# Attention of a decoder step: probabilities transposed in two PSUM banks, cached keys in one, and the first W_o tile in the decode banks

## The chip, the cores and the metric

The kernel runs on one core of one Trainium2 chip. The metric is device time in microseconds (us): the median of several executions of the whole program. On the core, TensorE (PE) multiplies and transposes into PSUM (8 banks of 512 float32 numbers for each of the 128 partitions), and VectorE (DVE), ScalarE (ACT) and GpSimd (POOL) work beside it. Each engine takes its own instructions strictly in the order in which they are written; semaphores tie the engines together. SyncE (SP) issues nearly all DMAs, in its own written order.

## What is computed

One decoder layer with forgetting attention, for a prompt of 512 new tokens and for 8 sample sequences of 4 new tokens each that see 1024 cached tokens. Sizes: model width 2048, 16 query heads and 4 key/value heads of 128, cache pages of 128 tokens, MLP width 8192, all float32.

```
xp, xs = rms_norm(hp, attn_norm[i]), rms_norm(hs, attn_norm[i])
qp, kp, vp = project_qkv(xp, w_qkv[i], q_norm[i], k_norm[i])          # the same for xs
k_all = concatenate([gather_past(cache_k[i], page_table), ks_])      # 8 pages a sequence
v_all = concatenate([gather_past(cache_v[i], page_table), vs])
mix_p = fox_attention(qp, kp, vp, c_p, c_p, 0, 128)                  # softmax(q k / sqrt(128) + c[t] - c[s]), causal
mix_s = fox_attention(qs, k_all, v_all, c_s[:, past:], c_s, past, 4)
hp = hp + mix_p @ w_o[i]                                             # the same for hs
hp = hp + square(relu(rms_norm(hp, mlp_norm[i]) @ w_up[i])) @ w_down[i]
```

## The kernel before

All 544 tokens go through as columns. The program is a row of stages: norm and QKV projection, attention (about 363 to 583 us of the profiled span), W_o, and the MLP's up and down projections. The matmuls of the large stages split a float32 operand in a high and a low part (`w_hi`, `w_lo`, `act_hi`, `act_lo`).

**Slots.** Attention is a row of 68 slots, u = 0 to 67, written out by Python on every engine. The prompt has 64 units (16 heads by 4 query tiles of 128); unit u has t + 1 key tiles, where t = u mod 4. Below, "slot 14" is one pass of the loop `for u in range(NU + VALUE_LAG)` on each engine. In slot u PE runs

1. `scores(u)`: unit u's scores, two matmul records of up to 512 columns, in bank 0 or 1. It waits for `biased` of unit u - 2.
2. `score_seq(b)` in the slots where a sample sequence b has all its keys (SEQ_SLOT: 7, 14, 20, 27, 33, 40, 46, 53). It writes banks 6 and 7.
3. `turn_page(n)` for the cached key pages of this slot (four 128x128 transposes each). Page n has slot 1 + 13n // 16, so that a slot has one page or two: two in the slots 1, 5, 9, then 14, 18, 22, then 27, 31, 35, then 40, 44, 48. They take the banks 2 and 3 in turns.
4. `turn_out(b)`, then `turn_probs(u - 3)`: t + 1 transposes of unit u - 3's probabilities, in bank 4.
5. `values(u - 4)`: unit u - 4's products of values with the transposed probabilities, in bank 5.
6. For a sample sequence, 3 slots after its SEQ_SLOT, `turn_sprob(b)`, and 4 slots after it `s_values(b)` (line 2182 first, then 2185 and 2189), in banks 6 and 7.
7. From slot 60 on, `mixed_chunk(c)`: the first W_o tile, chunk by chunk. It accumulates in `acc(1)`, which is the banks 2 and 3.

**Who empties the banks.** The even pages are copied to `kcT` by ACT (line 964, after `exps(u)`, line 940, in the slot), the odd ones by DVE (line 1514, after `logits(u)`, lines 1491 and 1498, and before `s_logits(b)`, line 1529, in the slot). `s_maxima(b)` (line 1536) follows a slot later on DVE, `s_exps(b)` (line 969) on ACT two slots after SEQ_SLOT, before `take_pT`. ACT copies the transposed probabilities to `pT` (`take_pT`, line 950), in slot u after its key copy. DVE inverts the row sums (line 1506), POOL multiplies the probabilities with them (line 806).

**Waits that matter.** `turn_page(n)` waits for the copy of page n - 2. `turn_probs(x)` waits for the `pT` copy of unit x - 1, and `values(x - 1)`, right behind it, for the same copy. SP issues the load of page p of the next sequence (line 511) after page p of this one was transposed; behind it in SP's order stand the stores of the new keys and values, the loads of `c_dec` (line 527) and of `c_row` (line 504). After attention SP waits for the last `values`, then loads the next W_o weights.

Of the kernel before, what the change touches and what calls it, by code (L numbers as in the profile page):

```python
# [12 lines left out]
P = 128  # L13
# [3 lines left out]
def fox_layer(nc, x_prompt, x_sample, cache_k, cache_v, cache_logf, page_table, attn_norm, w_qkv, q_norm,  # L17
              k_norm, w_fgate, b_fgate, w_o, mlp_norm, w_up, w_down,
              y_prompt, y_sample, nk_prompt, nv_prompt, nf_prompt, nk_sample, nv_sample, nf_sample):
    _, SEQ, D = x_prompt.shape  # L20
    NB, DS, _ = x_sample.shape
    _, NPOOL, PAGE, NKV, HD = cache_k.shape
    NH = cache_logf.shape[3]
    NPG = page_table.shape[1]
# [8 lines left out]
    UC = 8  # L33
# [15 lines left out]
    with ExitStack() as ctx:  # L49
        def sem(name):  # L50
            return ctx.enter_context(nc.semaphore(name))
# [5 lines left out]
        def at(name, shape, dt, offset=None):  # L57
            n = 4
            for s in shape[1:]:
                n *= s  # L60
            if offset is None:
                offset = top[0]
                top[0] += -(-n // 64) * 64
            return nc.alloc_sbuf_tensor_at(name, shape, dt, offset=offset), offset, offset + n
# [6 lines left out]
        act_hi, act_at, _ = at("act_hi", [P, KC, T], F32R)  # L71
        act_lo, _, act_end = at("act_lo", [P, KC, T], F32R)
# [3 lines left out]
        w_hi, w_hi_at, _ = at("w_hi", [P, 2, UC, P], F32R)  # L76
        w_lo, w_lo_at, w_lo_end = at("w_lo", [P, 2, UC, P], F32R)
# [3 lines left out]
        ident, _, _ = at("ident", [P, P], F32)  # L81
# [108 lines left out]
        ps = ctx.enter_context(nc.psum_tensor("ps", [P, 8, 512], F32))  # L190
# [2 lines left out]
        u_rows = nc.dram_tensor("u_rows", [DFF // P // 2, P, 7, HALF], F32).ap()  # L193
        c_cache = nc.dram_tensor("c_cache", [NB, NH, NPG, PAGE], F32).ap()

        SCORE_BANK, PAGE_BANK, PT_BANK, OUT_BANK, SEQ_BANK = 0, 2, 4, 5, 6

        def row_of(n):
            return c_row[:, n % 2] if n < LATE // QT else late_row[:, n % 2]
# [1 line left out]
        def probs_of(u):  # L201
            return probs[:, u % NPS] if u < LATE else late_probs[:, u % NPS]

        def pT_of(u):
            return pT[:, u % 2] if u < LATE else late_pT[:, u % 2]

        def unit_of(u):
            return u // QT, u % QT, (u % QT + 1) * P
# [14 lines left out]
        def pages_of(slot):  # L223
            return [n for n in range(NB * NPG) if PAGE_SLOT[n] == slot]

        def seq_at(slot, lag):
            return [b for b in range(NB) if SEQ_SLOT[b] + lag == slot]
# [4 lines left out]
        def acc(slot, rows=P):  # L232
            return ps[0:rows, 2 * slot:2 * slot + 2, 0:HALF]
# [22 lines left out]
        acc_free = [sem("acc_free0"), sem("acc_free1")]  # L256
# [9 lines left out]
        head_std = sem("head_std")  # L266
# [21 lines left out]
        pT_made = sem("pT_made")  # L288
# [5 lines left out]
        kcT_act = sem("kcT_act")  # L294
        kcT_dve = sem("kcT_dve")
# [19 lines left out]
        s_out = sem("s_out")  # L315
# [35 lines left out]
        T_V, T_K, T_Q, T_O = 1, 5, 9, 25  # L351
        NQ = DFF // (2 * P)
        LAST = KC - 4
# [59 lines left out]
            return 5 * v + kind + 1  # L413

        def o_acc(m):
            return acc((2, 3, 0, 1)[m - LAST]) if m >= LAST else acc((T_O + m) % 2)

        def o_unit(m, half):
            return U_O + 2 * m + half if m < LAST else U_O + 2 * LAST + 4 * half + m - LAST
# [10 lines left out]
        def k_slot(p):  # L430
            return k_low[:, p, :] if p < 4 else k_high[:, p - 4, :]
# [416 lines left out]
        def _(act):  # L848
# [95 lines left out]
            def take_pT(u):  # L944

                n, t, w = unit_of(u)
                act.wait_ge(p_turned, u + 1)
                if u >= 2:
                    act.wait_ge(pv_done, u - 1)
                nc.scalar.copy(pT_of(u)[:, 0:w], ps[:, PT_BANK, 0:w]).then_inc(pT_made, 1)  # L950

            def take_out(h):
                act.wait_ge(pv_done, 2 * h + 2)
# [355 lines left out]
        def _(dve):  # L1309
# [198 lines left out]
            def take_kT(n):  # L1508

                b, p = n // NPG, n % NPG  # L1510
                dve.wait_ge(k_turned, n + 1)
                if p % 4 == 1 and b:
                    dve.wait_ge(half_scored, 2 * b + p // 4 - 1)
                nc.vector.tensor_copy(kcT[:, p // 4, :, (p % 4) * P:(p % 4 + 1) * P],
                                      ps[:, PAGE_BANK + 1, :].rearrange("p (g n) -> p g n", g=NKV)).then_inc(kcT_dve, 1)

            def s_biases(b):

# [446 lines left out]
        def _(pe):  # L1965
# [4 lines left out]
            for c in range(KC):  # L1970
# [4 lines left out]
                for t, (t0, n) in enumerate(token_tiles):  # L1975
                    o = 2048 + 1024 * (c % 2) + t0
                    ins = pe.transpose(psf[:, o:o + n], x_tok[0:n, t, c * P:(c + 1) * P], ident[0:n, 0:n])
# [8 lines left out]
            def chunk(out, wh, wl, h, l, start, stop):  # L1986

                for a in range(2):
                    cols = slice(a * HALF, (a + 1) * HALF)
                    pe.matmul(out[:, a, :], wh, l[:, cols], start=start, stop=False)  # L1990
                    pe.matmul(out[:, a, :], wh, h[:, cols], start=False, stop=False)  # L1991
                for a in range(2):
                    cols = slice(a * HALF, (a + 1) * HALF)
                    ins = pe.matmul(out[:, a, :], wl, h[:, cols], start=False, stop=stop)  # L1994
                return ins
# [45 lines left out]
            for i in range(NKV // 2):  # L2041
                for k in range(2):
                    u, t = U_V + 2 * k, T_V + k
# [27 lines left out]
            for b in range(NB):  # L2071
                ins = pe.matmul(psf[:, 3072 + b * PAGE:3072 + (b + 1) * PAGE],
                                lf_page[:, b * NPG:(b + 1) * NPG, :].rearrange("p n h -> p (n h)"), tri[:],
                                start=True, stop=True)
# [42 lines left out]
            def turn_probs(u):  # L2117
                n, t, w = unit_of(u)
                pe.wait_ge(normed, u + 1)
                if u == 0:  # L2120
                    pe.wait_ge(head_std, NKV + NH)
                else:
                    pe.wait_ge(pT_made, u)
                for j in range(t + 1):
                    ins = pe.transpose(ps[:, PT_BANK, j * P:(j + 1) * P], probs_of(u)[:, j * P:(j + 1) * P], ident[:])  # L2125
                ins.then_inc(p_turned, 1)

            def values(u):
                n, t, w = unit_of(u)
                g = n // GRP  # L2130
                if u == 0:
                    pe.wait_ge(kv_act, 2)
                    pe.wait_ge(kv_dve, 2)
                pe.wait_ge(pT_made, u + 1)
                if u >= 2:
                    pe.wait_ge(out_evac, u // 2)
                for j in range(t + 1):
                    ins = pe.matmul(ps[:, OUT_BANK, (u % 2) * P:(u % 2 + 1) * P], v_tok[:, j, g * P:(g + 1) * P],  # L2138
                                    pT_of(u)[:, j * P:(j + 1) * P], start=j == 0, stop=j == t)
                ins.then_inc(pv_done, 1)  # L2140


            def turn_page(n):

                b, p = n // NPG, n % NPG
                if n == 0:
                    pe.wait_ge(acc_free[1], T_O // 2)
                if n >= 2:
                    pe.wait_ge(kcT_dve if n % 2 else kcT_act, n // 2)
                pe.wait_ge(page_loaded[p], 16 * (b + 1))  # L2150
                for g in range(NKV):
                    ins = pe.transpose(ps[:, PAGE_BANK + n % 2, g * P:(g + 1) * P], k_slot(p)[:, g * P:(g + 1) * P], ident[:])
                ins.then_inc(k_turned, 1)

            def score_seq(b):
# [37 lines left out]
            def turn_out(b):  # L2193
                pe.wait_ge(s_scaled, b + 1)
                pe.transpose(ps[:, SEQ_BANK + 1, 0:P], s_outr[:], ident[:]).then_inc(s_outT, 1)


            def mixed_chunk(c):

                if c == 0:  # L2200
                    pe.wait_ge(acc_free[T_O % 2], T_O // 2)
                if c % UC == 0:
                    pe.wait_ge(w_lo_made, U_O + c // UC + 1)
                pe.wait_ge(mix_lo, c + 1)
                k = (U_O + c // UC) % 2
                ins = chunk(acc(T_O % 2), w_hi[:, k, c % UC, :], w_lo[:, k, c % UC, :], act_hi[:, c, :], act_lo[:, c, :],
                            c == 0, c == KC - 1)
                if c % UC == UC - 1:
                    ins.then_inc(unit_used, 1)
# [4 lines left out]
            for u in range(NU + VALUE_LAG):  # L2214
                if u < NU:
                    scores(u)
                for b in seq_at(u, 0):
                    score_seq(b)
                if u < 3:
                    for n in range(5 + 2 * u, min(7 + 2 * u, 10)):  # L2220
                        turn_kv(n)
                for n in pages_of(u):
                    turn_page(n)
                for b in seq_at(u, 5):
                    turn_out(b)
                if u >= TURN_LAG and u - TURN_LAG < NU:
                    turn_probs(u - TURN_LAG)
                if u >= VALUE_LAG:
                    values(u - VALUE_LAG)
                for b in seq_at(u, 3):  # L2230
                    turn_sprob(b)
                for b in seq_at(u, 4):
                    s_values(b)
                for c in range(KC - 1):
                    if MIXED_SLOT[c] + 1 == u:
                        mixed_chunk(c)
# [6 lines left out]
            with pe.Fori(1, LAST // 2) as i:  # L2243
                for k in range(2):
                    u, t = U_O + 2 * k, T_O + k
# [3 lines left out]
            for half in range(2):  # L2249
                for m in range(LAST, KC):  # L2250
# [4 lines left out]
                    u = o_unit(m, half)  # L2255
# [136 lines left out]
```

## Time and profile before

| | |
|---|---|
| time, median of 3 runs | 2172.47 us (2171.1 to 2176.3) |
| the profiled execution's own time | 2175.96 us |
| its span, first to last instruction | 2174.1 us |
| PE busy | 2097.3 us, 96% |
| DVE busy | 1589.6 us, 73% |
| ACT busy | 1033.8 us, 48% |
| mean granted TensorE clock | 0.990 |

The profiled execution took 1.9 us more than its span, and 3.5 us more than the median. PE is the engine to read: what matters in a stretch is how long PE stood idle in it, what ended that idle time, and at which clock it worked.

### The profile page before, as it was taken

How to read it: one execution, taken by the hardware profiler on the slowest of the kernel's cores; microseconds unless marked ns; L12 is line 12 of the kernel's file. 1: busy time of each engine (PE TensorE's matmuls, PEld its weight loads, DVE VectorE, ACT ScalarE, POOL GpSimd, SP SyncE). 2: the span in 40 equal slices, each digit the busy share in tenths (PEclk: the TensorE clock that was granted, in tenths of full speed). 3: DMA queues.
4: the chain of work that ended last, by engine and by line, in shares of the span. 5: the costliest groups of instructions: out<-in, count | busy, mean ns of one | idle time of the engine just before them, and what ended most of it. 6: DMA issues, size and time to landing. Idle time of an engine off the chain costs nothing.

```text
span 2174.1 us, 43250 instructions
## 1 busy us (share of the span) xinstructions
PE 2097.3 (96%) x16713; PEld 2039.7 (94%) x16713; DVE 1589.6 (73%) x2525; ACT 1033.8 (48%) x1955; POOL 205.1 (9%) x241
## 2 busy tenths in 40 slices
PE   6999998899799989999999999997999999999999
PEld 5999998676799989999999999997999999999999
DVE  6456666455433498888888888888888888888876
ACT  4232333455523355555555555555555555555554
POOL 5410001444201040000000000000000000000000
PEclk9999999999999999999999999999999999999999
DMA  4333323875232226454554645475555554545553
GB/s 129 91 90 83 92 83 117 274 237 171 64 88 87 85 54 171 123 161 138 145 154 129 170 117 166 133 227 168 165 144 154 143 145 142 151 141 144 163 167 104
DMA packets 461856, 299.52 MB, mean 138 GB/s; under 512 B 21953, under 2 KB 439361, under 8 KB 461713
## 3 DMA queue, kind: packets, MB, share of 16 engines
q1 hardware_dynamic: 459376, 296.63, 47.5%
q0 software_dynamic: 2336, 1.05, 0.4%
q8 instruction: 81, 1.33, 0.3%
q14 instruction: 63, 0.51, 0.1%
HBM read 259.16 MB, written 38.47 MB: 137 GB/s over the span
## 4 chain that ended last, share of the span: by engine, by line
PE 87%; DVE 5%; ACT 2%; DMA 2%; SPq 2%; issue 2%; POOL 1%; POOLq 0%; ACTq 0%; DVEq 0%
PE ps L2269 10%; PE ps L2272 10%; PE ps L2271 10%; PE ps L2331 10%; PE ps L2333 9%; PE ps L2332 9%; PE ps L1990 7%; PE ps L1991 7%; PE ps L1994 7%; DMA d_raw<-u_rows 1%; PE ps L2114 1%; PE ps L2138 1%; POOL tmp_c L777 1%; PE ps L2185 1%; PE ps L2125 1%
## 5 line engine op out<-in xcount | busy, mean ns | idle before, releaser
L2331 PE MATMUL ps<-d_fac,w_hi 128*128 128x272 f32 x1792 | 523.3, 292 | 13.5 <-ACT c_buf L1214 6.7
L2333 PE MATMUL ps<-d_fac,w_lo 128*128 128x272 f32 x1792 | 519.0, 290 | 0.0
L2332 PE MATMUL ps<-d_fac,w_hi 128*128 128x272 f32 x1792 | 517.0, 289 | 0.0
L1990 PE MATMUL ps<-act_lo,w_hi 128*128 128x272 f32 x1312 | 359.1, 291 | 10.5 <-DVE w_lo L1313 8.5
L1991 PE MATMUL ps<-act_hi,w_hi 128*128 128x272 f32 x1312 | 356.9, 290 | 0.0
L2331 PEld LDWEIGHTS ps<-d_fac,w_hi 128*128 128x128 f32 x1792 | 338.0, 189 | 16.8 <-ACT c_buf L1214 6.9
L2332 PEld LDWEIGHTS ps<-d_fac,w_hi 128*128 128x128 f32 x1792 | 338.5, 189 | 0.0
L2333 PEld LDWEIGHTS ps<-d_fac,w_lo 128*128 128x128 f32 x1792 | 337.8, 188 | 0.0
L1994 PE MATMUL ps<-act_hi,w_lo 128*128 128x272 f32 x1312 | 274.0, 290 | 0.0
L1990 PEld LDWEIGHTS ps<-act_lo,w_hi 128*128 128x128 f32 x1312 | 249.8, 190 | 11.5 <-issue 7.7
L1991 PEld LDWEIGHTS ps<-act_hi,w_hi 128*128 128x128 f32 x1312 | 249.6, 190 | 0.0
L1313 DVE TENSOR_TENSOR w_lo<-w_raw,w_hi 128x1024 fp32r<-128x1024 f32 x82 | 101.5, 1238 | 193.4 <-ACT w_hi L854 193.2
L2269 PE MATMUL ps<-t_lo,w_hi 128*128 128x272 f32 x768 | 223.9, 292 | 4.9 <-issue 2.4
L2269 PE MATMUL ps<-b_lo,w_hi 128*128 128x272 f32 x768 | 223.3, 291 | 2.0 <-issue 2.0
L2272 PE MATMUL ps<-t_hi,w_lo 128*128 128x272 f32 x768 | 222.8, 290 | 0.0
L2272 PE MATMUL ps<-b_hi,w_lo 128*128 128x272 f32 x768 | 222.8, 290 | 0.0
L2271 PE MATMUL ps<-t_hi,w_hi 128*128 128x272 f32 x768 | 221.8, 289 | 0.0
L2271 PE MATMUL ps<-b_hi,w_hi 128*128 128x272 f32 x768 | 221.8, 289 | 0.0
L854 ACT CAST w_hi<-w_raw 128x1024 fp32r<-128x1024 f32 x82 | 86.0, 1049 | 268.9 <-PE ps L1994 265.2
L1994 PEld LDWEIGHTS ps<-act_hi,w_lo 128*128 128x128 f32 x1312 | 207.1, 190 | 0.0
L1081 ACT CAST w_hi<-s_sum 128x512 fp32r<-128x512 f32 x192 | 116.0, 621 | 140.3 <-PE ps L2272 72.8
L1081 ACT CAST w_hi<-w_raw 128x512 fp32r<-128x512 f32 x192 | 119.0, 622 | 110.3 <-PE ps L2272 107.2
(250 smaller groups left out, 4324.4 us busy)
## 6 DMA issues: line engine op xcount, KB each, us to landing
w_raw<-in_w_up SPq DMA_DIRECT2D x128, 512.0 KB, 5.6
w_raw<-in_w_down SPq DMA_DIRECT2D x100, 512.0 KB, 4.6
w_raw<-in_w_qkv SPq DMA_DIRECT2D x48, 512.0 KB, 3.8
u_rows<-t_buf SPq DMA_DIRECT2D x128, 136.0 KB, 4.4
d_raw<-u_rows SPq DMA_DIRECT2D x31, 544.0 KB, 3.9
w_raw<-in_w_o SPq DMA_DIRECT2D x32, 512.0 KB, 3.9
v_page<-in_cache_v SPq DMA_DIRECT2D x64, 256.0 KB, 5.4
d_raw<-u_rows SPq DMA_DIRECT2D x31, 408.0 KB, 5.2
```

The lines of the kernel that those rows point to most:

```text
L854: nc.scalar.copy(w_hi[:, k % 2], w_raw[:, k % 4]).then_inc(w_hi_made, 1)
L1081: nc.scalar.copy(w_half(w_hi, (QH * q + n) % 4), factor(n)).then_inc(a_hi, 1)
L1313: nc.vector.tensor_tensor(w_lo[:, k % 2], w_raw[:, k % 4], w_hi[:, k % 2], ALU.subtract).then_inc(w_lo_made, 1)
L1990: pe.matmul(out[:, a, :], wh, l[:, cols], start=start, stop=False)
L1991: pe.matmul(out[:, a, :], wh, h[:, cols], start=False, stop=False)
L1994: ins = pe.matmul(out[:, a, :], wl, h[:, cols], start=False, stop=stop)
L2269: pe.matmul(out, wh[:, c % 4], lo[:, c], start=start and c == 0, stop=False, skip_group_check=not start)
L2271: pe.matmul(out, wh[:, c % 4], hi[:, c], start=False, stop=False, skip_group_check=not start)
L2272: ins = pe.matmul(out, wl[:, c % 4], hi[:, c], start=False, stop=c == UC - 1, skip_group_check=not start)
L2331: pe.matmul(out, wh[:, c % 4], lo, start=start and c == 0, stop=False, skip_group_check=not start)
L2332: pe.matmul(out, wh[:, c % 4], hi, start=False, stop=False, skip_group_check=not start)
L2333: ins = pe.matmul(out, wl[:, c % 4], hi, start=False, stop=c == UC - 1, skip_group_check=not start)
```

## The change

Bank 4 goes to the cached keys' pages, alone; the transposed probabilities get the banks 2 and 3 and take turns in them. A page's transposes now wait for the copy of the page just before (ACT's for an odd page, DVE's for an even one). A unit's transposes wait for the `pT` copy of the unit two before. Where a slot has two pages, the second is turned after `values(u - 4)`. The first W_o tile accumulates in the banks 6 and 7, and its first chunk waits for the last sample sequence's output.

```diff
-        SCORE_BANK, PAGE_BANK, PT_BANK, OUT_BANK, SEQ_BANK = 0, 2, 4, 5, 6
+        SCORE_BANK, PT_BANK, PAGE_BANK, OUT_BANK, SEQ_BANK = 0, 2, 4, 5, 6
...
-            return acc((2, 3, 0, 1)[m - LAST]) if m >= LAST else acc((T_O + m) % 2)
+            return acc((2, 3, 0, 1)[m - LAST]) if m >= LAST else acc((T_O + m) % 2 if m else 3)
...
-                nc.scalar.copy(pT_of(u)[:, 0:w], ps[:, PT_BANK, 0:w]).then_inc(pT_made, 1)
+                nc.scalar.copy(pT_of(u)[:, 0:w], ps[:, PT_BANK + u % 2, 0:w]).then_inc(pT_made, 1)
...
-                                      ps[:, PAGE_BANK + 1, :].rearrange("p (g n) -> p g n", g=NKV)).then_inc(kcT_dve, 1)
+                                      ps[:, PAGE_BANK, :].rearrange("p (g n) -> p g n", g=NKV)).then_inc(kcT_dve, 1)
...
-                if u == 0:
-                    pe.wait_ge(head_std, NKV + NH)
+                if u < 2:
+                    pe.wait_ge(acc_free[1], T_O // 2)
                 else:
-                    pe.wait_ge(pT_made, u)
+                    pe.wait_ge(pT_made, u - 1)
...
-                    pe.wait_ge(acc_free[1], T_O // 2)
-                if n >= 2:
-                    pe.wait_ge(kcT_dve if n % 2 else kcT_act, n // 2)
+                    pe.wait_ge(head_std, NKV + NH)
+                else:
+                    pe.wait_ge(kcT_act if n % 2 else kcT_dve, (n + 1) // 2)
...
-                    pe.wait_ge(acc_free[T_O % 2], T_O // 2)
+                    pe.wait_ge(s_out, NB)
...
-                for n in pages_of(u):
+                for n in pages_of(u)[0:1]:
                     turn_page(n)
...
                 if u >= VALUE_LAG:
                     values(u - VALUE_LAG)
+                for n in pages_of(u)[1:]:
+                    turn_page(n)
```

The order of PE's instructions changes in the slots with two pages alone (in slot 1 nothing stands between the two); the orders of DVE, ACT and SP are the same. PE in slot 14, where sequence 1's scores (L2167) stand ahead of the pages 16 and 17, and the first of slot 15:

```order
 L2114 MATMUL ps<-kq 128x384
 L2167 MATMUL ps<-kcT,q_pack 32x512 x8
-L2152 MATMUL ps<-ident,k_low 128x128 x8
+L2152 MATMUL ps<-ident,k_low 128x128 x4
 L2125 MATMUL ps<-ident,probs 128x128 x4
 L2138 MATMUL ps<-pT,v_tok 128x128 x3
+L2152 MATMUL ps<-ident,k_low 128x128 x4
 L2114 MATMUL ps<-kq 128x512
```

Page 17, DVE's, has moved behind the transposes of unit 11 and the values of unit 10. PE in slot 31, where `s_values(3)` (L2182, L2185) ends the slot:

```order
 L2174 MATMUL ps<-ident,sprob 128x128 x8
 L2114 MATMUL ps<-kq 128x512
-L2152 MATMUL ps<-ident,k_high 128x128 x8
+L2152 MATMUL ps<-ident,k_high 128x128 x4
 L2125 MATMUL ps<-ident,probs 128x128
 L2138 MATMUL ps<-pT,v_tok 128x128 x4
+L2152 MATMUL ps<-ident,k_high 128x128 x4
 L2182 MATMUL ps<-ident,p_new 32x128
 L2185 MATMUL ps<-v_page,spT 32x128 x32
```

Page 38 now stands directly ahead of the sample sequence's value products. PE in slot 35 and the head of slot 36:

```order
 L2114 MATMUL ps<-kq 128x512
-L2152 MATMUL ps<-ident,k_low 128x128 x8
+L2152 MATMUL ps<-ident,k_low 128x128 x4
 L2125 MATMUL ps<-ident,probs 128x128
 L2138 MATMUL ps<-pT,v_tok 128x128 x4
+L2152 MATMUL ps<-ident,k_low 128x128 x4
 L2114 MATMUL ps<-kq 128x128
 L2152 MATMUL ps<-ident,k_high 128x128 x4
```

Page 43 now stands behind the values of unit 31 and ahead of the scores of unit 36.

## Rows read from the trace of the kernel before

**Rows 1.** The page: the span, and busy time by engine.
```profile
span 2174.1 us, 43250 instructions
PE 2097.3 (96%) x16713; PEld 2039.7 (94%) x16713; DVE 1589.6 (73%) x2525; ACT 1033.8 (48%) x1955; POOL 205.1 (9%) x241
```

**Rows 2.** Waits, 363 to 600 us: who waited for whom, us, times, longest.
```profile
PE ps L2125 <- ACT pT L950: 13.0, 12, 4.6
```

**Rows 3.** Groups by line and form, 363 to 585 us: the key copies.
```profile
L1514 DVE COPY kcT<-ps 128x512 f32<-128x512 f32 x32 | 22.0, 687 | 6.6 <-PE ps L2152 6.2
...
L964 ACT COPY kcT<-ps 128x512 f32<-128x512 f32 x32 | 18.2, 570 | 6.4 <-PE ps L2152 6.4
```

**Rows 4.** Timeline, slots 14 and 15: start, us, engine, line, operation.
```profile
413.74 1.09 PE L2152 MATMUL ps<-ident,k_low 128*128 128x128 f32 x8
...
414.43 0.59 ACT L964 COPY kcT<-ps 128x512 f32<-128x512 f32 x1 [0.80 <-PE ps L2152]
...
414.67 0.60 PE L2125 MATMUL ps<-ident,probs 128*128 128x128 f32 x4
...
414.87 0.69 DVE L1514 COPY kcT<-ps 128x512 f32<-128x512 f32 x1 [1.98 <-PE ps L2152]
...
415.48 1.21 DVE L1529 SCALAR_TENSOR_TENSOR sprob<-ps,c_dec 128x1024 f32<-128x1024 f32 x1
...
415.78 1.02 PE L2114 MATMUL ps<-kq 128*128 128x512 f32 x2
...
416.84 0.56 DVE L1491 CUSTOM_DVE_ANT_0 probs<-ps,c_row 128x384 f32<-128x384 f32 x1
```

**Rows 5.** Timeline, slot 17.
```profile
421.03 0.35 ACT L950 COPY pT<-ps 128x256 f32<-128x256 f32 x1
...
421.53 0.52 PE L2125 MATMUL ps<-ident,probs 128*128 128x128 f32 x3 [0.49 <-ACT pT L950]
```

**Rows 6.** Timeline, slots 35 and 36.
```profile
479.77 0.69 DVE L1514 COPY kcT<-ps 128x512 f32<-128x512 f32 x1
...
480.19 0.39 PE L2114 MATMUL ps<-kq 128*128 128x128 f32 x2
...
480.61 0.56 ACT L964 COPY kcT<-ps 128x512 f32<-128x512 f32 x1
481.08 1.15 ACT L969 ACTIVATE sprob<-sprob,s_nbias 128x1028 f32<-128x1028 f32 x1
...
482.89 0.46 PE L2138 MATMUL ps<-pT,v_tok 128*128 128x128 f32 x2
```

**Rows 7.** Timeline, slot 31.
```profile
466.69 0.69 DVE L1514 COPY kcT<-ps 128x512 f32<-128x512 f32 x1
...
467.49 0.27 PE L2182 MATMUL ps<-ident,p_new 128*32 128x128 f32 x1
```

**Rows 8.** Timeline, slot 42.
```profile
499.15 0.60 PE L2152 MATMUL ps<-ident,k_low 128*128 128x128 f32 x4
...
499.64 0.57 ACT L964 COPY kcT<-ps 128x512 f32<-128x512 f32 x1
...
501.19 0.83 PE L2138 MATMUL ps<-pT,v_tok 128*128 128x128 f32 x6
```

**Rows 9.** Timeline, slots 1 to 8: the start of attention.
```profile
373.25 0.66 PE L2152 MATMUL ps<-ident,k_low 128*128 128x128 f32 x4 [0.38 <-ACT kcT L964]
...
373.56 0.33 SPq L511 DMA_DIRECT2D k_low<-in_cache_k  x1
...
393.60 1.27 POOL L798 TENSOR_TENSOR c_diag<-c_row,causal 128x512 f32<-128x512 f32 x1 [12.44 <-DMA c_row<-c_rows]
```

**Rows 10.** Busy time by stretch: start:end, us, PE, PEld, DVE, ACT, POOL, PEclk, DMA share, GB/s.
```profile
520.00:523.00 3.00, 1.62 (x11) 0.98 (x9) 1.39 (x7) 2.15 (x6) 1.56 (x1) 1.00 0.97 173
523.00:526.00 3.00, 2.64 (x16) 2.67 (x17) 1.03 (x8) 1.68 (x6) 1.77 (x3) 0.71 0.87 328
526.00:528.00 2.00, 2.00 (x8) 1.29 (x8) 0.69 (x3) 1.28 (x2) 0.99 (x1) 0.58 0.06 22
```

More of the change, by code:

```diff
@@ L2119, in turn_probs @@
                 pe.wait_ge(normed, u + 1)
-                if u == 0:
-                    pe.wait_ge(head_std, NKV + NH)
+                if u < 2:
+                    pe.wait_ge(acc_free[1], T_O // 2)
                 else:
-                    pe.wait_ge(pT_made, u)
+                    pe.wait_ge(pT_made, u - 1)
                 for j in range(t + 1):
-                    ins = pe.transpose(ps[:, PT_BANK, j * P:(j + 1) * P], probs_of(u)[:, j * P:(j + 1) * P], ident[:])
+                    ins = pe.transpose(ps[:, PT_BANK + u % 2, j * P:(j + 1) * P], probs_of(u)[:, j * P:(j + 1) * P], ident[:])
                 ins.then_inc(p_turned, 1)
@@ L2146, in turn_page @@
                 if n == 0:
-                    pe.wait_ge(acc_free[1], T_O // 2)
-                if n >= 2:
-                    pe.wait_ge(kcT_dve if n % 2 else kcT_act, n // 2)
+                    pe.wait_ge(head_std, NKV + NH)
+                else:
+                    pe.wait_ge(kcT_act if n % 2 else kcT_dve, (n + 1) // 2)
                 pe.wait_ge(page_loaded[p], 16 * (b + 1))
                 for g in range(NKV):
-                    ins = pe.transpose(ps[:, PAGE_BANK + n % 2, g * P:(g + 1) * P], k_slot(p)[:, g * P:(g + 1) * P], ident[:])
+                    ins = pe.transpose(ps[:, PAGE_BANK, g * P:(g + 1) * P], k_slot(p)[:, g * P:(g + 1) * P], ident[:])
                 ins.then_inc(k_turned, 1)
@@ L2205, in mixed_chunk @@
                 k = (U_O + c // UC) % 2
-                ins = chunk(acc(T_O % 2), w_hi[:, k, c % UC, :], w_lo[:, k, c % UC, :], act_hi[:, c, :], act_lo[:, c, :],
+                ins = chunk(o_acc(0), w_hi[:, k, c % UC, :], w_lo[:, k, c % UC, :], act_hi[:, c, :], act_lo[:, c, :],
                             c == 0, c == KC - 1)
```

## The prediction, made before the changed kernel ran

> **What bounds the kernel now.** The page comes first: of a span of 2174.1 us PE is busy for 2097.3 [rows 1]. So only what keeps PE idle, or makes it work at a lower clock, can move the time. The change touches attention alone, some 190 us between 380 and 583 us. The table of waits for that stretch says what there is to win: PE waited 12 times, 13.0 us in all, to transpose probabilities until ACT had copied the ones before, 4.6 us of it at once [rows 2]. I then went through the timeline slot by slot at the places where these waits stand. They are not spread evenly: apart from the 4.6 us at the start they lie in the slots one to three after a sample sequence's scores, where DVE (long logits, row maximum) and ACT (long exponential) are late and PE catches up with them. Between those places PE is the late one. So I look for two things: what the second bank for the probabilities saves in the late slots, and what DVE and ACT, the late engines there, lose by the order of the second page.
>
> All terms are made against the profiled execution, whose own time is 2175.96 us, 3.5 us above the median of 2172.47. I add the sum to the median.
>
> **The probabilities' two banks.** Before, the transposes of unit x waited for the copy of unit x - 1, and the values of unit x - 1, right behind, wait for the same copy. The second bank therefore takes no copy off the path. It lets t + 1 transposes run ahead of the wait instead of after it. One transpose costs 0.11 us: eight for two pages from 413.74 to 414.67, then four up to the value products, which with them fill 414.67 to 415.78 [rows 4]. In slot 17 three transposes started at 421.53, after ACT's copy of 421.03 to 421.38 [rows 5]: now they lie under the copy and the values start 0.33 us earlier. Over the 12 waits, with one to four transposes each, that is 27 transposes, at most 3.0 us. The large wait gives at most 0.2 of its 4.6 us: it ends with a chain of DMAs (below), not with a bank.
>
> **The second page of a slot, after sequence scores (slots 14, 27, 40).** Here the page moved back is DVE's, and DVE cannot start the long logits of the sequence (line 1529) before it has copied that page: its copy stands ahead of them in its order, and they followed it without a gap, at 415.48 [rows 4]. In slot 14 page 17 was transposed right after page 16, 0.44 us into the pair. Now four transposes and six value records stand between, 414.67 to 415.78, or 1.1 us. The page starts 1.1 us later and so does DVE's copy, its logits, the next unit's logits (416.84), the row maximum, ACT's exponential and the copy that PE waits for in slot 17. The wait for ACT's copy of page 16 (414.43 + 0.57 = 415.0) is over by then. Slot 27 has 1.0 us of PE work between. Slot 40 has 0.44 us only, but the page must await ACT's copy, which ends about 1.26 us after the first page's start (415.0 - 413.74), so 0.8 us. Together 2.9 us on the path; the waits at its end give back three, four and one transposes, 0.9 us. **Term: +2.0.** Bounds: 0, if DVE had slack that the rows don't show, and 2.9.
>
> **The second page ahead of a sequence's value products (slots 18, 31, 44).** In slot 31 DVE copied the first page until 466.69 + 0.69 = 467.38, and PE began with the sequence's value step at 467.49 [rows 7]. Page 38 can now start only at 467.5 and takes 0.44 us, all of it new on PE, while the 0.44 saved ahead of it is spent waiting. In slot 18 the copy ends earlier and some 0.2 us are left; slot 44 is like slot 31. **+1.0** (0 to 1.3).
>
> **The second page in the slot of the exponential (slots 22, 35, 48, and 9).** In slot 35 ACT copied page 42 until 481.17; page 43 must wait for that, ends at 481.6, and DVE's copy, 0.69, ends at 482.4 where it was 480.46. Page 44 then waits for it, ends at 482.9, two transposes follow, and the values that started at 482.89 start at 483.2 [rows 6]. So 0.3 us there, the same in 48; in slot 22 the unit before is so wide that nothing is lost. Slot 9 comes right behind the long wait at the start, where every operation is late at once: between -0.3 and +1.5 by the same working; I take +0.3. **+0.9** (-0.3 to 2.1).
>
> **Single pages.** The new wait for the page just before ends ahead of one that PE had anyway. In slot 42 page 51 started at 499.15; now it waits for ACT's copy (to 500.2), takes 0.44, four transposes 0.44, and the values start at 501.1, where they started at 501.19 [rows 8]. With one or two transposes in the same place a loss of 0.1 or 0.2 stands instead. DVE's copies take 0.69 and ACT's 0.57 [rows 3], between pages that mostly lie over 1.3 us apart. **+0.2** (-0.3 to 1.5).
>
> **The start.** Page 1 stood right behind page 0; now it waits for ACT's copy of page 0, which released PE at 373.25 [rows 9]. SP's next key load was issued at 373.56 and waits for page 1, which is transposed at 373.8 at the earliest: +0.35, and again something at page 2. Behind that load SP issues without a pause the stores, `c_dec` and `c_row`, and POOL stood until 393.60 for that last one [rows 9]; the whole kernel goes on from there. PE and DVE themselves come some 3 us late to slot 7, which the long wait there covers; with that cover gone they would cost it all. **+0.5** (0 to 1.0; the load may land no later if it queues in any case).
>
> **The end.** From slot 53 on there are no pages, only the second bank's gain: five transposes in three waits. **-0.5** (0 to -0.6). The first W_o tile in the banks 6 and 7 costs nothing: its first chunk waits for the last sequence's output, but its operand already did, on ACT, ahead of it. After the last values SP loads W_o weights as before, so what attention loses is not made up behind it.
>
> **Sum:** 2.0 + 1.0 + 0.9 + 0.2 + 0.5 - 0.5 = 4.1, and with the median 2176.6 us.
>
> **Rivals.** *The second bank pays and the rest is covered:* DVE's later copy runs into slack, and the transposes' 3.0 us are won in full: 2169.5. For it: DVE was idle 1.98 us ahead of its copy in slot 14 [rows 4]. Against it: that idle time stands before the page, and nothing stands between the copy and line 1529. *The terms cancel, or the change does not do what it says:* 2172.5. *The clock:* the new order joins PE's short gaps to longer ones. In 523 to 528 us, behind two gaps (PE busy 1.62 of the 3 us before), the granted clock was 0.71 and 0.58, that is for most of it at 1.2 instead of 2.4 GHz, which lost 3 x 0.29 + 2 x 0.42 = 1.7 us [rows 10]; the similar gaps of the other sequences passed without it. In the slots 22, 35 and 48 PE would stand 1.4 to 1.7 us at once, for ACT's copy. Each fall costs 1.7; from two more on the change is slower by over 0.3%. With three: 2181.7. *The single bank paces the pages:* were each of the 64 pages to wait out its neighbour's copy, 0.57 or 0.69 [rows 3], it would cost 40 us: 2212. It decides where a copy ends after PE's arrival and no later wait covers it; slot 42 says it is covered, so I give it little.
>
> The Trainium skill ("Perfetto Trace Analysis", Optimizing Tensor Performance, Matmuls) says that independent groups should rotate through banks so that copies overlap the next matmuls. By that rule the keys lose and the probabilities gain; taken alone for the keys it is the last rival, taken alone for the probabilities the first. The trace agrees for neither in full, since order and late engines decide here.
>
> **How the numbers follow.** Forecast 0.45; second bank pays 0.17, a quarter of it with clock regained in a low stretch and so below 2166; cancel 0.17; clock 0.18; pages paced 0.03. 0.3% is 6.5 us, about what a measurement of this kernel can tell from no change: 2166.0 to 2179.0. Faster 0.04; slower 0.21 (the last two), same 0.75. The range runs from the second bank's full gain to the clock case, 2168.5 to 2182.5.
>
> **What would show it.** Right: waits of line 2125 for line 950 nearly gone, with waits of the value products (2138) for it and of page transposes (2152) for the key copies in their place; DVE's copy of page 17 starting 2.2 us after the start of page 16's transposes instead of 1.1; nothing changed after attention but a shift. PE's idle time in attention would be some 4 us larger. Wrong: line 1529 starting as early as before in slots 14, 27, 40, or the granted clock differing over stretches of several us.

## The result, and the profile after

The changed kernel takes 2181.78 us, median of 8 runs (2175.96 to 2186.68), beside 2172.7 us (2171.1 to 2176.99, 8 runs) for the kernel before, whose median of 3 runs was 2172.47. The ratio is 1.0038, 95% interval [1.0029, 1.0048]; a repeat on another chip gave 1.0048 [1.0035, 1.0061]. It is slower, by about 9 us, where the prediction said 4. The profiled execution took 2184.45 us. Its page answers [rows 1]:

```profile
span 2182.9 us, 43251 instructions
...
PE 2098.4 (96%) x16713; PEld 2038.5 (93%) x16713; DVE 1590.6 (73%) x2525; ACT 1033.7 (47%) x1955; POOL 205.4 (9%) x241
```

The span grew by 8.8 us and PE's busy time by 1.1, so nearly all of it is time in which PE stood. The table of waits, 363 to 600 us, shows what PE now waits for (engine, buffer and line, what it waited for: us in all, times, longest):

```profile
PEld ps L2152 <- ACT kcT L964: 21.8, 19, 4.2
DVE kcT L1514 <- PE ps L2152: 20.8, 12, 3.1
...
PE ps L2152 <- ACT kcT L964: 15.6, 12, 3.9
...
PE ps L2138 <- ACT kq L954: 5.8, 7, 2.0
PE ps L2152 <- DVE kcT L1514: 5.2, 7, 2.6
```

The same three waits of PE in the kernel before:

```profile
PE ps L2152 <- ACT kcT L964: 1.9, 3, 0.9
...
PE ps L2138 <- ACT kq L954: 0.7, 2, 0.6
PE ps L2152 <- DVE kcT L1514: 0.7, 1, 0.7
```

The 13.0 us in which the probabilities' transposes waited for their own copy [rows 2] are gone, all twelve times. In their place the page transposes (line 2152) wait 20.8 us for the two engines that copy keys, where they waited 2.6 before, and the value products (2138) wait 5.8 us, where it was 0.7, for `kq` line 954. That is `take_out`, ACT's copy of a finished head out of bank 5, and I had not named it. The second engine that pays is DVE: it stood 20.8 us ahead of its key copies; before it was 6.2 [rows 3].

The timeline of slots 14 and 15, beside [rows 4] (start, us, engine, line, operation, idle time before it):

```profile
416.00 0.66 PE L2152 MATMUL ps<-ident,k_low 128*128 128x128 f32 x4
...
416.69 0.59 ACT L964 COPY kcT<-ps 128x512 f32<-128x512 f32 x1 [0.80 <-PE ps L2152]
...
417.60 0.60 PE L2152 MATMUL ps<-ident,k_low 128*128 128x128 f32 x4
...
418.24 0.69 DVE L1514 COPY kcT<-ps 128x512 f32<-128x512 f32 x1 [3.08 <-PE ps L2152]
418.85 1.21 DVE L1529 SCALAR_TENSOR_TENSOR sprob<-ps,c_dec 128x1024 f32<-128x1024 f32 x1
...
420.05 0.54 DVE L1491 CUSTOM_DVE_ANT_0 probs<-ps,c_row 128x384 f32<-128x384 f32 x1
```

DVE's copy of page 17 starts 2.24 us after the start of page 16, where it was 1.13. DVE's idle time ahead of it grew from 1.98 to 3.08 us, and line 1529 and the next logits follow without a gap, as before. Nearly all of it goes on: the logits of slot 14 stood 2.3 us behind those of the kernel before, those of slot 16 stood 3.2 behind.

### The profile page after: what moved, and what is told of

The parts are those of the page before. It is cut to its first block, busy times and chain, and to the rows that moved or that the text cites. A ratio compares the mean times of both kernels' runs of the same rounds, so it can differ in the third digit from the quotient of the medians.

```text
span 2182.9 us, 43251 instructions
## 1 busy us (share of the span) xinstructions
PE 2098.4 (96%) x16713; PEld 2038.5 (93%) x16713; DVE 1590.6 (73%) x2525; ACT 1033.7 (47%) x1955; POOL 205.4 (9%) x241
## 4 chain that ended last, share of the span: by engine, by line
PE 86%; DVE 5%; ACT 2%; DMA 2%; issue 2%; SPq 1%; POOL 1%; POOLq 0%; ACTq 0%; DVEq 0%
PE ps L2271 10%; PE ps L2274 10%; PE ps L2273 10%; PE ps L2333 10%; PE ps L2335 9%; PE ps L2334 9%; PE ps L1990 7%; PE ps L1991 7%; PE ps L1994 7%; DMA d_raw<-u_rows 1%; PE ps L2114 1%; PE ps L2152 1%; PE ps L2138 1%; POOL tmp_c L777 1%; PE ps L2185 1%
```

## Where the time comes from, slot by slot

The same event can be looked up in every trace. The table gives the start of DVE's last logits instruction (line 1498) of some slots, less its start in the profiled execution of the kernel before (390.38 us in slot 7, 572.14 in slot 63). Only differences between columns count.

| logits of slot | 7 | 13 | 16 | 26 | 30 | 34 | 39 | 42 | 48 | 53 | 63 |
|---|---|---|---|---|---|---|---|---|---|---|---|
| changed kernel | 0.0 | 2.2 | 3.2 | 3.6 | 4.6 | 4.9 | 5.3 | 6.1 | 6.4 | 5.4 | 5.4 |
| e1, changed, again | -1.4 | 0.7 | 1.7 | 2.1 | 3.1 | 3.4 | 3.8 | 4.6 | 4.8 | 3.9 | 5.4 |
| e2, order alone | -1.6 | -2.5 | -1.6 | -1.4 | -0.4 | -0.4 | -0.4 | 0.6 | 1.0 | -0.4 | -0.4 |
| e3, page bank alone | -1.7 | 0.4 | 1.5 | 1.8 | 2.9 | 3.3 | 3.7 | 4.5 | 5.0 | 4.0 | 5.4 |
| e4, changed, logits first | -0.6 | 0.8 | 0.9 | 1.3 | 1.2 | 1.5 | 3.5 | 3.3 | 3.6 | 2.6 | 4.1 |
| e5, two page banks early | -0.7 | -0.9 | 0.0 | 0.4 | 1.4 | 1.8 | 2.3 | 3.1 | 3.5 | 2.5 | 2.5 |
| e6, before, W_o bank | -2.5 | -3.2 | -3.2 | -3.2 | -3.2 | -3.2 | -3.2 | -3.2 | -3.2 | -4.6 | -4.6 |
| e7, changed, old place | -0.7 | 1.2 | 2.2 | 4.3 | 5.2 | 6.5 | 7.1 | 7.9 | 8.4 | 8.9 | 10.4 |
| e8, before, logits first | -2.2 | -2.9 | -2.9 | -2.9 | -3.1 | -3.1 | -3.1 | -4.0 | -4.0 | -5.5 | -5.4 |
| e12, e8 again | -0.9 | -1.3 | -1.3 | -1.3 | -1.5 | -1.5 | -1.5 | -2.4 | -2.4 | -2.5 | -2.5 |

e6 is the kernel before up to slot 60, so its row says how one execution of it differs from another: level from slot 13 to slot 48, with two steps, -0.6 (before rounding) by slot 13 and -1.4 between 48 and 53. The second lies where the profiled execution of before had a low clock (523 to 528 us [rows 10]) and e6 had not. At the first, before had a low clock from 391 to 401 us and e6 a shorter one, 390 to 393. Against that row the changed kernel has lost 2.8 us between the slots 7 and 13 and then 4.2 more by slot 48. What comes afterwards coincides with stretches in which the clocks differ.

## The experiments

e1 to e4 ran on one chip, e5 to e8 and e9 to e12 on one each, with the kernel before beside them (2173.64, 2174.66 and 2173.91 us). The differences in us below are of medians, against the kernel before of the same chip. Where kernels of two chips are compared (e5 with e3, e7, e10 and e11 with e1 and e3), it is these differences that are compared.

**e1, the changed kernel again,** without an edit.

> The changed kernel once more, as the measure for the runs beside it and to see how its clock falls from execution to execution. Both theories: 8 to 10 us above before (ratio 1.0038), its own times some 10 us apart, against 6 us for before. If the spread comes from the granted clock, the profile shows low stretches at other places than the first profile of the changed kernel, which had them in 394 to 404, 582 to 586 and 596 to 602 us, and none at 523 to 528, where before had one.

2183.11 us, 1.0048 [1.0035, 1.0061]: +9.5. The steps of the first trace come back at the same slots and of the same size. Only the clock's steps moved.

**e2, the order alone:** the kernel before with the second page behind the values.

```diff
-                for n in pages_of(u):
+                for n in pages_of(u)[0:1]:
                     turn_page(n)
...
                     values(u - VALUE_LAG)
+                for n in pages_of(u)[1:]:
+                    turn_page(n)
```

> The banks of before (two for pages, one for probabilities), the second page of a slot behind the values, as in the change. Theory order: the long logits of a sequence in the slots 14, 27 and 40 start 0.8 to 1.1 us later because DVE's page copy stands ahead of them, and nothing gives that back here: +2.9 us against before (2175.6). Nothing at the slots 18, 31, 44 or 22, 35, 48, since there the page finds the other bank free. Theory bank: the order alone costs nothing (within 0.5 us), the single page bank makes the whole loss.

2176.05 us, 1.0009 [1.0000, 1.0018]: +2.4. The table shows +0.9, +1.0 and +1.0 at the slots 14, 27 and 40, the three in which the late page is DVE's, +0.2 after 18 and +0.4 after 44, and nothing at 22 and 35, 3.5 in all from slot 13 to slot 48. With two page banks a later page costs mostly through what stands behind it on DVE. The steps after 18 and 44, where the late page is ACT's, had not been expected, and no run here explains them.

**e3, the page bank alone:** the changed kernel with all probabilities in one bank again.

```diff
-                nc.scalar.copy(pT_of(u)[:, 0:w], ps[:, PT_BANK + u % 2, 0:w]).then_inc(pT_made, 1)
+                nc.scalar.copy(pT_of(u)[:, 0:w], ps[:, PT_BANK, 0:w]).then_inc(pT_made, 1)
...
-                    pe.wait_ge(pT_made, u - 1)
+                    pe.wait_ge(pT_made, u)
...
-                    ins = pe.transpose(ps[:, PT_BANK + u % 2, j * P:(j + 1) * P], probs_of(u)[:, j * P:(j + 1) * P], ident[:])
+                    ins = pe.transpose(ps[:, PT_BANK, j * P:(j + 1) * P], probs_of(u)[:, j * P:(j + 1) * P], ident[:])
```

> The changed kernel with the probabilities in one bank again (unit x waits for the copy of unit x - 1), pages still in one bank: what is left is what the second bank of the probabilities is worth. My sum says 3.0 us in attention and 0.5 at its end: 3 us slower than the changed kernel, 12 above before. Rival: the values of even units wait for the copy of the outputs (ACT line 954) behind the same pT copy, in the changed kernel 7 times and 5.8 us, so that the bank gives back only the transposes of odd units, and the kernel is 1 us or less slower than the changed one.

2180.92 us, 1.0037 [1.0024, 1.0050]: +7.3. It isn't slower than the changed kernel, and its row stays within 0.3 us of that of e1 at every slot of the table. So the second bank of the probabilities is worth nothing, and the page bank costs what lies between e3 and e2, 4.9 us by the medians. Not all of that need be waiting for copies. The two rows part by 3.1 us between the slots 7 and 13, by 1.0 from there to 48, and by 1.9 behind that, where e3 had a low clock (0.52 at 550 to 553 us) and e2 had not (1.00). How much of the 4.9 is clock isn't shown. PE's waits from 413 to 556 us, in e1:

```profile
PE ps L2152 <- ACT kcT L964: 8.2, 8, 1.5
PE ps L2138 <- ACT kq L954: 4.1, 5, 2.0
PE ps L2152 <- DVE kcT L1514: 1.7, 5, 0.6
...
PE ps L2138 <- ACT pT L950: 0.3, 1, 0.3
```

and in e3:

```profile
PE ps L2152 <- ACT kcT L964: 8.2, 8, 1.5
PE ps L2125 <- ACT pT L950: 3.5, 5, 1.7
PE ps L2152 <- DVE kcT L1514: 1.7, 5, 0.6
PE ps L2138 <- ACT kq L954: 1.2, 2, 0.6
```

The waits for the key copies are the same to a tenth. Of the 3.5 us that the second bank takes from the transposes, the value products wait 3.2 instead: 4.4 against 1.2 in these rows. Slots 17 and 18 show how. e1 first, then e3:

```profile
422.78 0.49 PE L2125 MATMUL ps<-ident,probs 128*128 128x128 f32 x3
423.11 0.71 PE L2138 MATMUL ps<-pT,v_tok 128*128 128x128 f32 x4
...
426.04 0.39 ACT L954 COPY kq<-ps 128x256 f32<-128x256 f32 x1
...
426.57 0.91 PE L2138 MATMUL ps<-pT,v_tok 128*128 128x128 f32 x6 [0.36 <-ACT kq L954]
```

```profile
422.99 0.52 PE L2125 MATMUL ps<-ident,probs 128*128 128x128 f32 x3 [0.25 <-ACT pT L950]
423.35 0.61 PE L2138 MATMUL ps<-pT,v_tok 128*128 128x128 f32 x4
...
425.83 0.39 ACT L954 COPY kq<-ps 128x256 f32<-128x256 f32 x1
...
426.36 0.91 PE L2138 MATMUL ps<-pT,v_tok 128*128 128x128 f32 x6
```

e1 runs 0.21 us late here. In slot 17 the second bank does what it should: e1 starts its values at 423.11, e3 at 423.35, which is 0.45 us better. In slot 18 the values of the next, even unit need bank 5, which ACT empties at the end of its slot; e1 waits 0.36 us for that, and both are 0.21 us apart again.

**e6, the W_o bank alone:** the kernel before with the first W_o tile in the banks 6 and 7.

```diff
-            return acc((2, 3, 0, 1)[m - LAST]) if m >= LAST else acc((T_O + m) % 2)
+            return acc((2, 3, 0, 1)[m - LAST]) if m >= LAST else acc((T_O + m) % 2 if m else 3)
...
-                    pe.wait_ge(acc_free[T_O % 2], T_O // 2)
+                    pe.wait_ge(s_out, NB)
...
-                ins = chunk(acc(T_O % 2), w_hi[:, k, c % UC, :], w_lo[:, k, c % UC, :], act_hi[:, c, :], act_lo[:, c, :],
+                ins = chunk(o_acc(0), w_hi[:, k, c % UC, :], w_lo[:, k, c % UC, :], act_hi[:, c, :], act_lo[:, c, :],
```

> The kernel before with only the first W_o tile moved to the banks 6 and 7 (its first chunk then waits for the last sample sequence's output). Both the prediction (banks 0) and the order of waits say no difference: 2173.6 as the kernel before on the same chip, within 1 us, and the first W_o chunk no later. Rival 'the end': the 1.5 us that the changed kernel lost behind the last sequence, at the values of the last units and at the start of W_o, belong to these banks: 2175.1.

2175.01 us, 1.0002 [0.9993, 1.0011]: +0.4, no difference. The rival for the end falls.

**e5, two page banks for the first 16 pages:** e3 with, in the page's bank and waits,

```diff
+        EARLY = 16
+        def page_bank(n):
+            return PAGE_BANK - 1 if n < EARLY and n % 2 else PAGE_BANK
...
+                elif n < EARLY:
+                    pe.wait_ge(kcT_dve if n % 2 else kcT_act, n // 2)
...
```

> The kernel e3 (changed kernel with the probabilities in one bank) with two banks in turns again for the first 16 cached pages (slots 1 to 13), one for the other 48. e3 was 4.9 us slower than e2, which has the same order and two page banks throughout. Its trace puts 2.2 to 2.5 us of that in the slots 9 to 11, behind the long wait for c_dec, 0.8 us at the slots 31 and 35, and the rest after slot 50. Theory 'the start': the first 16 pages are where the single bank costs, since every engine is late at once there: 2.5 us faster than e3, 2178.4, with the logits of the slots 10 to 13 as early as in e2 and a constant shift from there to slot 30. Rival 'the single bank costs everywhere alike': 16 of 64 pages give back a quarter of 4.9 us, 2179.7. Rival 'the clock': what the slots 9 to 11 lost hangs on a clock fall that comes all the same: 2180.9, as e3.

2179.72 us, 1.0032 [1.0020, 1.0044]: +5.1 where e3 had +7.3, though the intervals of the ratios overlap. The trace is plainer. e3's step up to slot 13, +2.1, is gone (-0.2), and from there the rows of both climb alike, to 5.0 and 3.5 at slot 48. The clock doesn't explain it: e5 had a granted clock of 0.50 from 390 to 400 us, e3 from 396 to 403, so e5 had the longer stretch of the two. (e2 had 1.00 throughout there, and from slot 7 to 13 it gained 0.8 us on e5.) Slot 9 in e3 and in e5 (whose lines are numbered 5 to 11 higher: 2163 is 2152, 2119 is 2114, 945 is 940, 969 is 964):

```profile
396.09 0.51 ACT L940 ACTIVATE probs<-probs,nmax 128x256 f32<-128x256 f32 x1 [1.90 <-DVE nmax L1498]
...
396.60 0.56 ACT L964 COPY kcT<-ps 128x512 f32<-128x512 f32 x1
...
397.21 1.12 PE L2152 MATMUL ps<-ident,k_low 128*128 128x128 f32 x4 [1.72 <-ACT kcT L964]
398.12 1.49 PE L2114 MATMUL ps<-kq 128*128 128x384 f32 x2
```

```profile
397.02 1.06 PE L2163 MATMUL ps<-ident,k_low 128*128 128x128 f32 x4
397.22 0.51 ACT L945 ACTIVATE probs<-probs,nmax 128x256 f32<-128x256 f32 x1 [1.90 <-DVE nmax L1503]
...
397.72 0.56 ACT L969 COPY kcT<-ps 128x512 f32<-128x512 f32 x1
397.87 1.49 PE L2119 MATMUL ps<-kq 128*128 128x384 f32 x2
```

In e3 the copy of page 10 stands on ACT behind the exponential of unit 9, and that waits for DVE, which has a sequence's row maximum to do first. PE, the next scores and everything behind stand for it: e3's exponential is 1.13 us ahead of e5's, its scores 0.25 behind. In e5 page 11 has a bank of its own and PE doesn't wait there.

**e7, the second page in its old place:** the changed kernel with the loop `for n in pages_of(u)` whole again, ahead of `turn_out`.

> The changed kernel with the second page of a slot directly behind the first again. Theory 'the order repairs what the single bank costs': the second page waits for the copy of the first, which ends about 1.3 us after the first page's start where its transposes end after 0.44, so PE stands 0.8 us in each of the 12 slots with two pages, 9.6 us, less the 2.4 us that the order alone cost (DVE's page then comes 0.8 instead of 1.1 us late): 2188 to 2190. Rival 'the copies are covered': PE is early in most of these slots and the unit's own waits follow, so that the place of the second page is worth 0 to 2 us, either way: 2181 to 2185.

2189.54 us, 1.0075 [1.0061, 1.0088]: +14.9, 5.4 us slower than the changed kernel. PE's wait for ACT's key copies in 413 to 556 us:

```profile
PE ps L2152 <- ACT kcT L964: 11.3, 10, 2.5
```

It was 8.2, eight times. Its rows climb by 7.2 from slot 13 to 48, where the changed kernel's climb by 4.2. Some of the 5.4 may be clock: the mean granted clock of e7's profiled execution was 0.983, of e1's 0.990. So the moved page costs time by itself and saves more than that once the pages have a single bank.

**e4, the long logits first:** the changed kernel with DVE's `s_logits` ahead of its key copy.

```diff
+                for b in seq_at(u, 0):
+                    s_logits(b)
                 for n in pages_of(u):
                     if n % 2:
                         take_kT(n)
-                for b in seq_at(u, 0):
-                    s_logits(b)
```

> The changed kernel with two lines of DVE exchanged: in the slots 14, 27 and 40 the long logits (line 1529) stand ahead of the key copy (line 1514). Theory order: they start when the scores are done, as in before, and the kernel gains 2.5 us on the changed one (0.8 to 1.1 at each of the three). Theory bank: no difference, the pages' waits decide.

2178.39 us, 1.0030 [1.0019, 1.0042]: +4.7, so 4.7 us faster than e1 by the medians, though the intervals of the ratios overlap. The steps of about one microsecond at 14, 27 and 40 shrink to 0.1, -0.1 and -0.2. The +2.0 between 34 and 39 in its row is a stretch of low clock (0.83 for 483 to 493 us, 1.00 in e1).

**e8 and e12, the same edit on the kernel before.**

> The kernel before with the long logits of a sample sequence ahead of DVE's copy of a cached page in the slot. DVE stood idle 1.98 us ahead of that copy in slot 14, and the scores that the long logits need are written before the pages are turned. In e4 the same edit on the changed kernel took away the +1.0 at each of the slots 14, 27 and 40 and a little more (to -0.3). Theory 'DVE's order is worth something by itself': logits of the next unit 0.5 to 0.7 us earlier in the slots 14, 27 and 40, PE's wait for the probabilities' copy two slots later shorter by that: 2171.5 to 2172.1 beside 2173.6 for the kernel before. Rival 'it only makes room for the late page': before, the next unit's logits had to wait for PE's scores anyway, and the page's copy now lies late: 2173.6.

> e8 again: the kernel before with the long logits of a sequence ahead of DVE's key copy. In e8 it was 0.06% faster, with an interval on both sides of one, and its trace gained in slot 27 (0.2 us) and slot 40 (0.9 us), not in slot 14. Theory: about 1 us faster, ratio 0.9995. Rival: no difference, ratio 1.0000; then e8 and this one together hold less than 0.5 us.

2172.12 us, 0.9994 [0.9985, 1.0003], and 2174.33 us, 1.0001 [0.9992, 1.0010]. The medians show no difference that can be told: -2.5 and +0.4. The traces show more. Both rows step by -0.2 behind slot 27 and by -0.9 behind slot 40, and nowhere else from slot 13 to 48, where the kernel before (e6's row) is level. That is 1.1 us in each of two executions, and the mean of the two medians' differences is -1.1 as well. So a gain of about 1 us in attention is likely, smaller than the medians of one kernel can tell, and not the 3 us that the same edit takes from the three slots of the changed kernel. The order of DVE matters most once the page comes late. The best kernel of this study is the one before, perhaps with this edit.

**e9, e10, e11, a short exponential,** in the kernel before, the changed kernel and e3. These three kernels leave work out: a sample sequence's exponential covers its last 128 columns instead of 1028, so the sequences' attention isn't computed and their output is wrong. They serve for the timing alone.

```diff
-                nc.scalar.activation(sprob[:, 0:PAST + DS], sprob[:, 0:PAST + DS], ACT.Exp,
+                nc.scalar.activation(sprob[:, PAST + DS - P:PAST + DS], sprob[:, PAST + DS - P:PAST + DS], ACT.Exp,
```

> The kernel before with ACT's exponential of a sample sequence over its last 128 columns instead of all 1028 (so the other columns of the sequences' probabilities stay logits, and the sequences' attention isn't computed). 1028 columns took 1.15 us, 128 columns of a unit 0.40: 0.75 us less of ACT in each of 8 slots, and nothing else changed. Theory 'ACT sets the pace in the slots behind a sequence's scores': PE's waits for the probabilities' copy two slots behind the scores (0.49 us in slot 17) shorten, up to 0.75 each: 3 to 6 us faster than before, 2168 to 2171. Rival 'PE and DVE set it': 0 to 1 us, 2173 or more.

> The changed kernel with the same short exponential. Theory 'ACT sets the pace there': in the changed kernel PE's waits (for ACT's key copy, 8.2 us of PE in 413 to 556 us) stand behind the same ACT work, so it gains at least what the kernel before gains, 3 to 6 us: 2177 to 2180. The second bank of the probabilities, worth nothing beside e3 so far since PE only waits longer at its next page, should then show up against e11, by 1 us or more. Rival 'the second bank has nothing to give in any case': as e11 within 0.5 us.

> The kernel e3 (page bank alone, probabilities in one bank) with the same short exponential. Theory 'ACT sets the pace': faster than e3 by 3 to 6 us as well, but 1 us or more slower than e10. Rival: level with e10 within 0.5 us.

e9: 2168.49 us, 0.9975 [0.9965, 0.9984], -5.4. e10: 2178.56, 1.0023 [1.0014, 1.0032], +4.7 (the full kernel +9.5). e11: 2178.04, 1.0020 [1.0010, 1.0030], +4.1 (the full kernel +7.3). ACT's time is on the path: in e9's trace the logits move forward by 0.7 or 0.8 us for each sequence, in the slots 10, 17, 23, 30, 36, 43 to 44, 49 and 56 to 57, right behind its exponential, and by about what the instruction got shorter (1.15 to 0.39 us). PE's wait for the probabilities' copy, 413 to 556 us, is in the kernel before and in e9

```profile
PE ps L2125 <- ACT pT L950: 8.4, 11, 1.8
```

```profile
PE ps L2125 <- ACT pT L950: 3.5, 6, 1.0
```

In e10 and e11 the gain comes in the slots 17, 30, 43 to 44 and 57. (e10's row is also 1.1 us better than e1's behind slot 10, and e11's isn't; there e10's low clock was the shortest, about 398 to 401 us, so that this isn't put down to the bank.) In 22, 35 and 48, nothing came of it: PE's wait for ACT's key copies is 8.2 us, eight times, in both, as in e1. There the second page waits for ACT's copy of the first, which ACT makes ahead of the exponential, so that a shorter exponential doesn't help PE past it; that this is the reason is argued from the order and from that wait, not shown apart. The part on the second bank fell: with ACT relieved, e10 and e11 are as level as before (0.5 us the wrong way), and their traces show the same exchange, PE's waits in e10 and in e11:

```profile
PE ps L2138 <- ACT kq L954: 2.4, 3, 1.3
```

```profile
PE ps L2125 <- ACT pT L950: 1.3, 2, 1.0
PE ps L2138 <- ACT kq L954: 1.2, 2, 0.6
```

## Why the prediction was right and wrong, point by point

The sign and the kind of cause, a loss by what DVE and ACT do late, were right, and the time lies within the range; the sum, 4.1, was less than half of the 9 us that came. That the range held is in part luck. The time lies 0.7 us below its upper end, which was set by a case with three falls of the clock behind the second pages; those falls did not come. The prediction's own band for "slower", over 6.5 us, had a chance of 0.21, and that is what came. One of its signs of being wrong appeared too: the granted clock differed over stretches of several us (391 to 404, 523 to 528, 580 to 586 and 596 to 602 us). (Its "some 190 us between 380 and 583" are 203.)

- **The second page after sequence scores.** The delay was foreseen as 1.1, 1.0 and 0.8; the changed kernel shows 1.0, 1.0 and 0.8, e2 0.9, 1.0 and 1.0. The 0.9 that "the waits at its end give back" never came. **Term +2.0, measured +2.8.** The step that failed is the credit for the second bank.
- **The second page ahead of value products.** +1.0 foreseen; the rows climb 0.2, 0.3 and 0.3 there (slots 18, 31, 44): **+0.8.**
- **Slots 22, 35, 48.** 0, 0.3, 0.3 foreseen; +0.2, +0.4, +0.1: **+0.7 for +0.6.** The same term's **slot 9 was the largest miss: +0.3 was taken, +1.5 was its upper bound, and with the slots around it it came to +2.2,** or 2.8 against e6. I had worked out PE's and DVE's row there and not followed ACT's: the first page's copy stands behind an exponential that stands behind the row maximum. e5 shows that the single bank does it. The rule I used for slot 42, that the new wait ends ahead of one PE had anyway, holds only where ACT isn't late.
- **Single pages, the start.** No step was seen at the slots with one page from 13 on. At slot 7 the changed kernel was level with before (both waited for `c_dec`), and the repeat 1.4 us ahead. The start's +0.5 was not paid.
- **The end.** -0.5 was foreseen from five transposes. It is 0: the value products wait for `take_out` (0.77 us before one at 561.55, 0.94 us before one at 579.30). Then 1.5 us were lost between 579 and 586 us, at a low clock (0.75 and 0.69 in the rows of the next section).
- **The W_o banks** cost 0, as e6 shows.
- **The probabilities' second bank,** 3.0 us at most, spread over the terms: 0. The sentence "the values of unit x - 1, right behind, wait for the same copy" left out their other wait, for `out_evac`, which in every even unit stands right behind that copy on ACT. Before, the transposes of the next unit covered it; moved ahead of the wait they no longer do. The Trainium skill ("PSUM — Partial Sum Buffer", Engine vs sequencer instructions) calls ScalarE's queue strictly first in, first out. The rows of slot 18 agree.

Of the rivals, "the second bank pays" is refuted by e3. "The single bank paces the pages" had the right mechanism at too high a price: PE's waits for key copies grew from 2.6 to 20.8 us, but most of them took the place of other waits, and at most 4.9 us are left. *The clock:* in the slots 22, 35 and 48 PE did stand for ACT's copy, 1.36, 1.31 and 1.43 us at once, and the granted clock was 1.00 in all three places (440 to 450, 484 to 493 and 525 to 535 us). Those waits were foreseen rightly, the falls of the clock behind them did not come. By the rule of the Trainium skill that the prediction weighed ("Perfetto Trace Analysis", Optimizing Tensor Performance, Matmuls) the keys lose by having no second bank and the probabilities gain by having one; e3 less e2 agrees for the keys, with up to 4.9 us, and e3 beside e1 doesn't for the probabilities.

The measured terms sum to 2.8 + 0.8 + 0.7 + 2.2 = 6.5 us up to slot 48, the table's 6.4. Three steps follow where the clocks of the two traces differ: -1.0 where the low stretch at 523 to 528 us [rows 10] did not come, +1.5 at the end of attention, +1.1 at the start of W_o. With 0.8 us behind that, whose place wasn't found, they make up the 8.8 us of the span.

## What the runs showed that I had not expected

The kernel's low-clock stretches wander. Columns here are start:end, length, PE busy, granted clock, DMA share and GB/s. The changed kernel, at 550, around 583, and in the start of W_o:

```profile
550.00:553.00 3.00, 1.82 (x14) 1.00 0.18 68
580.00:583.00 3.00, 2.40 (x14) 0.75 0.00 0
583.00:586.00 3.00, 3.00 (x19) 0.69 0.00 0
590.00:596.00 6.00, 1.46 (x10) 0.93 0.92 240
596.00:600.00 4.00, 3.72 (x16) 0.50 1.20 290
600.00:604.00 4.00, 4.00 (x27) 0.76 0.55 136
```

and e1, the same program:

```profile
550.00:553.00 3.00, 3.00 (x14) 0.50 0.00 0
580.00:583.00 3.00, 2.40 (x20) 1.00 0.00 0
583.00:586.00 3.00, 3.00 (x28) 1.00 0.00 0
```

The changed kernel fell to 1.2 GHz (a granted clock of 0.50, so that 0.75 is half of a stretch) after 580 us and not at 550; e1 did the opposite. Each cost 1.5 us, e1's between the slots 53 and 63 of the table, the changed kernel's right behind slot 63. Of the single-bank kernels e3 fell at 550 too, while e5, the same program as e3 from slot 14 on, did not. What picks the place stays open: no run here varied it. The mean clock goes with the spread of one kernel's runs, up to 11 us: of the changed kernel's, the shortest, 2175.96 us, had a mean granted clock of 0.992, and the longest, 2186.68 us, one of 0.988. That is why the table's steps, not two spans, carry this study.

Whether the second bank would pay with two banks for the heads' outputs as well wasn't tried: all eight banks are in use. Nor were the two halves of bank 5 tried in turns. The Trainium skill ("PSUM — Partial Sum Buffer", PSUM bank collisions raise a hardware error) says that two engines must not use one bank of the same partitions at once, whatever the columns; no run here shows it.

## What to carry to other kernels

Before counting a second buffer as a gain, list every wait of the instruction that uses it, and ask where the next one is released: on an engine that works in order, a copy right behind the one you stopped waiting for takes its place at once. A buffer that two engines empty in turns joins their orders, so that the one's late exponential holds up the other's work; look for the price where every engine is late at once, behind a long stall, and follow there the engine that copies and not only the one that waits.
